# The modulation's matrix-vector products dealt to four column quadrants of the PE array

## The diff under test

The 16 matmuls of a slab no longer add into rows 0 and 1 of one accumulator. Matmul k = 4q + r writes rows 32q to 32q+31 of the bank, so that each of the four column quadrants q of the array adds up four of the sixteen partial products; r is the outer loop, so that neighbours go to different quadrants. The stationary operand is widened from 2 to 32 columns, 30 of them zero. VectorE copies 128 x 512 instead of 2 x 512, and the selection matmul has 128 rows instead of 2: its right operand `sel` has a one in rows 32q + v of column v, so that it transposes and adds up the four partial sums at once. GpSimd's set-up makes the new `sel` with four selections and clears the wider `csb`, and ScalarE's Silu waits for that.

```diff
--- before.py
+++ after.py
@@ -130,9 +130,9 @@
         identb = cbf(128)
         onesb = cbf(128)
         onesf = cf32(128)
-        sel = cf32(128)
+        sel = cf32(2)
         cvT = cf32(32).rearrange("p (k v) -> p k v", v=2)
-        csb = cbf(32).rearrange("p (k v) -> p k v", v=2)
+        csb = cbf(512).rearrange("p (k v) -> p k v", v=32)
         b_adaT = cf32(96).rearrange("p (m c) -> p m c", c=16)
         nvT = cf32(64).rearrange("p (m c) -> p m c", c=16)
         MODS = cf32(192).rearrange("p (m c v) -> p m c v", m=6, c=16, v=2)
@@ -161,7 +161,7 @@
         KCb = bf(28 * KB, 2048).rearrange("p (t f) -> p t f", f=1024)
         kb16 = bf(28 * KB, 2048).rearrange("p (t f) -> p t f", f=512)
         RING = 34 * KB
-        rtile = [f32(82 * KB + i * 2 * KB, 512)[0:2, :] for i in range(2)]
+        rtile = [f32(82 * KB + i * 2 * KB, 512) for i in range(2)]
         kcT = bf(86 * KB, NH * 512).rearrange("p (h t) -> p h t", t=512)
         VC = bf(94 * KB, 4096).rearrange("p (t f) -> p t f", f=1024)
         hT = bf(102 * KB, 16 * 1024).rearrange("p (k t) -> p k t", t=1024)
@@ -350,8 +350,12 @@
                             base=0, channel_multiplier=1).then_inc(*tick("pool", "ident"))
             G.memset(sel, 0.0).then_inc(*tick("pool", "zero_sel"))
             pool.wait_ge("pool", "zero_sel")
-            G.affine_select(out=sel, in_=sel, pattern=[[-1, 128]], compare_op=ALU.not_equal, fill=1.0,
-                            base=0, channel_multiplier=1).then_inc(*tick("pool", "sel"))
+            for q in range(4):
+
+                G.affine_select(out=sel, in_=sel, pattern=[[-1, 2]], compare_op=ALU.not_equal, fill=1.0,
+                                base=-32 * q, channel_multiplier=1).then_inc(*tick("pool", "sel", q))
+                pool.wait_ge("pool", "sel", q)
+            G.memset(csb, 0.0).then_inc(*tick("pool", "zero_csb"))
             G.memset(onesf, 1.0)
             G.memset(stats, 0.0).then_inc(*tick("pool", "consts"))
             for n, (key, parts) in enumerate(SLABS):
@@ -408,14 +412,17 @@
                 n = ADA_NO[(m, s)]
                 w, = slab_in_use(("ada", m, s))
                 ps = bank(n % 2, "dve", "ada", n)
-                for k in range(15):
-                    T.matmul(ps[0:2, :], lhsT=csb[:, k, :], rhs=w[:, k, :], start=(k == 0), stop=False)
-                T.matmul(ps[0:2, :], lhsT=csb[:, 15, :], rhs=w[:, 15, :], start=False, stop=True).then_inc(*tick("pe", "ada", n))
+
+                for r in range(4):
+                    for q in range(4):
+                        mm = T.matmul(ps[32 * q:32 * q + 32, :], lhsT=csb[:, 4 * q + r, :], rhs=w[:, 4 * q + r, :],
+                                      start=(r == 0), stop=(r == 3))
+                mm.then_inc(*tick("pe", "ada", n))
                 slab_done(("ada", m, s))
                 pe.wait_ge("dve", "ada", n)
                 ps = bank(2, "dve", "adaT", n)
                 for j in range(4):
-                    mm = T.matmul(ps[:, 2 * j:2 * j + 2], lhsT=rtile[n % 2][:, j * 128:(j + 1) * 128], rhs=sel[0:2, 0:2],
+                    mm = T.matmul(ps[:, 2 * j:2 * j + 2], lhsT=rtile[n % 2][:, j * 128:(j + 1) * 128], rhs=sel,
                                   start=True, stop=True)
                 mm.then_inc(*tick("pe", "adaT", n))
 
@@ -656,7 +663,8 @@
             act = Eng(nc.scalar, book)
             A = nc.scalar
             act.wait_ge("const", "all")
-            A.activation(out=csb, in_=cvT, func=AF.Silu).then_inc(*tick("act", "csb"))
+            act.wait_ge("pool", "zero_csb")
+            A.activation(out=csb[:, :, 0:2], in_=cvT, func=AF.Silu).then_inc(*tick("act", "csb"))
 
             def x_stats(g):
                 b, nt, _, _ = XG[g]
@@ -868,7 +876,7 @@
             def ada(m, s):
                 n = ADA_NO[(m, s)]
                 dve.wait_ge("pe", "ada", n)
-                V.tensor_copy(out=rtile[n % 2], in_=banks[BK[("ada", n)]][0:2, :]).then_inc(*tick("dve", "ada", n))
+                V.tensor_copy(out=rtile[n % 2], in_=banks[BK[("ada", n)]][:, :]).then_inc(*tick("dve", "ada", n))
                 dve.wait_ge("pe", "adaT", n)
                 for v in range(2):
                     src = banks[2][:, 0:8].rearrange("p (j v) -> p j v", v=2)[:, :, v]
```

## What the kernel has to compute

```python
def modulation(cvec, w_ada, b_ada):          # D_MODEL = 2048, N_MOD = 6
    m = (jax.nn.silu(cvec) @ w_ada + b_ada)[..., None, :]
    return jnp.split(m, N_MOD, axis=-1)
...
    sh1, sc1, g1, sh2, sc2, g2 = mods
    h = rms_norm(x, P['n_mix_pre']) * (1 + sc1) + sh1
    q, k, v, u, vb, ga, gb = in_projection(h, P)
    y = merge_branches(...)                  # attention, gMLP, gates, w_o
    x = x + g1 * rms_norm(y, P['n_mix_post'])
    return ffn_residual(x, sh2, sc2, g2, P)  # SwiGLU, D_FF = 5632
```

## Baseline

| | us |
|---|---|
| median of 3 runs | 2260.94 |
| lowest | 2257.91 |
| profiled execution, its own time | 2259.17 |
| profiled execution, span of the slowest core | 2258.1 |
| spans of the eight cores | 2243.4 to 2258.1 |
| PE busy (share of the span) | 1981.3 (88%) |
| DMA queue q0 (the slabs), share of 16 engines | 61.0% |

### Its profile

One profiled execution on the slowest core, in us unless ns is written; L12 is line 12 of the kernel. 1 busy time (PEld: TensorE's weight loads), 2 busy tenths in 40 slices (PEclk: granted clock), 3 DMA queues, 4 the chain that ended last, 5 costly groups with the idle time before them and its releaser, 6 DMA issues.

```text
span 2258.1 us, 22644 instructions; the slowest of 8 cores (2243.4 to 2258.1 us)
## 1 busy us (share of the span) xinstructions
PE 1981.3 (88%) x9280; PEld 927.9 (41%) x9280; DVE 443.9 (20%) x711; ACT 353.6 (16%) x663; POOL 139.8 (6%) x140
## 2 busy tenths in 40 slices
PE   2357999888998999999968899999999999999980
PEld 0134454432444444444444544444444444444430
DVE  0033111263233122121342200000100001000003
ACT  0044011244311100111131300000000001000000
POOL 1000000000000000000001010000000000000000
PEclk8668999979998999999989899999999999999995
DMA  9997786527785688874999555566665652746649
GB/s 144 197 204 108 105 136 115 98 37 110 115 120 86 98 114 118 118 112 66 196 229 128 109 75 75 77 78 78 79 79 78 78 83 34 128 71 119 103 148 336
DMA packets 245829, 258.72 MB, mean 115 GB/s; under 512 B 3936, under 2 KB 231264, under 8 KB 239840
## 3 DMA queue, kind: packets, MB, share of 16 engines
q0 software_dynamic: 228000, 195.31, 61.0%
q1 hardware_dynamic: 15424, 45.19, 6.3%
q10 hardware_dynamic: 2304, 16.78, 2.3%
HBM read 419.00 MB, written 29.36 MB: 199 GB/s over the span
## 4 chain that ended last, share of the span: by engine, by line
PE 84%; DMA 7%; DVE 4%; ACT 3%; issue 2%; SPq 0%; ACTq 0%; POOL 0%; DVEq 0%; POOLq 0%
PE bank L425 56%; PE bank L649 13%; PE bank L426 4%; DMA big<-w_ada 4%; PE bank L412 3%; PE bank L623 2%; DMA big<-y2s 1%; DMA big<-xin 1%; DVE big L983 1%; PE bank L434 1%; PE bank L522 1%; DMA y2s<-big 1%; PE bank L418 1%; ACT big L668 1%; PE bank L534 1%
## 5 line engine op out<-in xcount | busy, mean ns | idle before, releaser
L425 PE MATMUL bank<-big 128*128 128x512 bf16 (+1 forms) x5908 | 1344.9, 379 | 13.6 <-DVE big L926 6.8
L425 PEld LDWEIGHTS bank<-big 128*128 128x128 bf16 x5908 | 579.7, 98 | 705.8 <-issue 34.0
L649 PE MATMUL bank<-big 128*128 128x512 bf16 x1408 | 304.1, 379 | 0.0
L649 PEld LDWEIGHTS bank<-big 128*128 128x128 bf16 x1408 | 137.8, 98 | 166.5 <-issue 0.6
L412 PE MATMUL bank<-big 128*2 128x512 bf16 x360 | 94.1, 420 | 89.5 <-DMA big<-w_ada 89.5
L1142 DVE TENSOR_TENSOR big<-bank,big 128x512 bf16<-128x512 f32 x88 | 60.9, 692 | 546.8 <-PE bank L426 546.8
L426 PE MATMUL bank<-big 128*128 128x512 bf16 (+1 forms) x428 | 161.9, 378 | 0.0
L830 ACT ACTIVATE big<-bank 128x512 f32<-128x512 f32 x88 | 52.5, 597 | 547.7 <-PE bank L426 547.7
L412 PEld LDWEIGHTS bank<-big 128*2 128x2 bf16 x360 | 30.8, 90 | 147.5 <-issue 114.4
L777 ACT ACTIVATE big<-bank 128x512 bf16<-128x512 f32 x64 | 38.2, 597 | 313.1 <-PE bank L426 313.1
L871 DVE COPY big<-bank 2x512 f32<-2x512 f32 x24 | 16.3, 678 | 351.3 <-PE bank L413 351.3
(11 more groups left out here) (126 smaller groups left out, 857.6 us busy)
## 6 DMA issues: line engine op xcount, KB each, us to landing
big<-w_ada POOLq DMA_DIRECT2D x24, 2048.0 KB, 28.2
big<-w_in POOLq DMA_DIRECT2D x18, 2048.0 KB, 26.8
big<-w_gate POOLq DMA_DIRECT2D x22, 1024.0 KB, 10.6
big<-w_up POOLq DMA_DIRECT2D x22, 1024.0 KB, 14.7
big<-w_o POOLq DMA_DIRECT2D x8, 2048.0 KB, 23.8
big<-w_down POOLq DMA_DIRECT2D x8, 2048.0 KB, 15.5
big<-xin SPq DMA_DIRECT2D x2, 4096.0 KB, 36.7
big<-xin SPq DMA_DIRECT2D x8, 1024.0 KB, 19.1
```

The source lines that it names most:

```text
L425: T.matmul(ps, lhsT=lhs(k), rhs=rhs(k), start=(k == 0), stop=False)
L649: mm = T.matmul(ps[:, :], lhsT=actT[:, r0 + k, t * 128:(t + 1) * 128], rhs=w[:, k, :], start=(kk == 0 and k == 0), stop=(kk == 2 and k == ...
```

## A guess before measuring

Weight loads were taken to bound the first eight modulation slabs and TensorE the sixteen later ones, at about 2.0 us saved each. The sum was 2260.9 - 32 - 1 + 2 = 2230 us, range 2218 to 2256.

## Timing with the edit

Run time went down by 1.3%.

The changed kernel takes 2228.86 us in the median of 8 runs (2224.99 at the lowest), against 2258.78 us for the kernel before beside it: a ratio of 0.9867, 95% interval 0.9855 to 0.9879, or 30 us less.

What follows compares the result with a forecast made beforehand.

Steps and rivals of the forecast that it cites:

- What bounds the place: First eight modulation slabs wait for weights, 89.5 us, giving about 1 us; the sixteen later ones are TensorE-bound, giving 32 us.
- Why the matmuls became faster: In the late modulation slabs, four quadrants streaming at the same time need 0.86 us for four rounds; one matmul step was 0.215 us.
- What a group takes: Sixteen matmuls of a late slab: 1.5 to 1.8 us instead of 3.6, with weight loads in line at 1.35 us; saves about 2.0 us.
- the change of form: In each late slab's matmul group, changing the form of the matmuls was put at a few tenths of a microsecond.
- the wider selection: Selection loads in the modulation slabs have 128 rows instead of 2: 0 to 0.2 us a slab, at most 3 us.
- The copy was expected to stay as it was: Copy in each modulation slab: as long for 128 partitions as for 2, since its time goes with its 512 columns.
- What the weight ring takes back: Where the weight ring has little slack, savings can be lost in part; late slots come free only 2 us earlier; no loss sized.
- The way to the other side: Late slabs: quadrants don't overlap, matmuls keep 0.215 us, selection and form add 0.3 us a slab: 2266 us; no separate chance given.

## Afterwards

### Why the prediction held, and which of its steps did not

**What bounds the place: right but for the last stage.** The prediction said that the first eight modulation slabs wait for their weights and give nothing, and that the sixteen later ones stand in stretches that TensorE bounds. The projections start at 194.9 us before (mean of the cores) and at 194.9 on four cores and 198.2 on the others after; the wait for `w_ada` took the saved time up, 114.3 us in place of 89.5. In the stretch with the next six slabs every core gained 16 us (239.7 to some 223.3), which is six times 2.6 us and a little more. In the stretch with the last ten, four cores gained 29 us and four only 15: on these four, TensorE did not stay the only bound.

**Why the matmuls became faster: right.** The prediction said that matmuls in four column quadrants stream side by side. With all sixteen put in one quadrant, at the same stationary shape of 128 x 32, the group took 3.63 us instead of 1.05 and the kernel 2264.95 us instead of 2228.86, 1.0021 times the kernel before (1.0004 to 1.0039). This is the main cause of the measured 30 us: four matmuls of 512 columns stream at a time, so that four rounds of some 0.22 us (1.05 less the last matmul's 0.38, over three) replace sixteen. In the Trainium skill, the page TensorEngine Tiling (Array Packing), section Key Properties, says that different tiles can run their weight loads and matmuls in parallel; the trace agrees, with four matmuls in flight where one quadrant had one and the tail of the one before it.

**What a group takes: the term was mis-sized.** The prediction took 1.5 to 1.8 us for the sixteen, because it lined up sixteen weight loads of 84 ns. (These, with the tail of 0.38 us and a few tenths for the change of form, already add up to more than 1.7 us, so its lower end had no terms behind it.) The loads don't line up: loads of 97 ns at the median cover only 0.55 us of the group together. A late slab's loads and matmuls in the changed kernel, core 7:

```profile
945.25 0.55 PEld L418 LDWEIGHTS bank<-big 128*32 128x32 bf16 x16 [0.42 <-issue]
945.25 1.05 PE L418 MATMUL bank<-big 128*32 128x512 bf16 x16
```

The group takes 1.05 us, so a late slab gives 2.6 us and not 2.0, and sixteen give 42 us and not 32. The charges of the prediction against this, up to 3 us for the wider selection and a few tenths a slab for the change of form, came to nothing that shows: a selection takes 1.02 us before and after, and the first of the sixteen starts 0.31 us behind the last 128 x 128 matmul, before and after. The copy was expected to stay as it was, and grew by 12 ns.

**What the weight ring takes back: named, but not priced.** The prediction said that a part can be lost where the ring has little slack, and left it out of its sum. It is the largest term that the sum lacked: of the 42 us the chip kept 30, and in the last stretch the late cores took 14 us more than their partners (413.6 against 399.6). It cancels the error above: with the matmuls sized rightly and nothing for the ring, the sum would have been 2220 us. So the forecast of 2230 us came within 2 us of the measured time by luck: two errors of 10 us and more met. The range did not need that luck, as with either error alone the sum would have stayed within it (2220 or 2242 us). The place is the stage of the merge gates, behind attention and the gMLP, where `w_in` slabs alternate with slabs of `w_pa` and `w_pb` and six modulation slabs stand between them. The next `w_in` slab is issued when the one before it is used up, and is needed when one modulation slab and one `w_pa` or `w_pb` slab are through. GpSimd's timeline shows both ends, since it issues `w_pb` at the end of `w_pa`. Before, core 0, then after, core 7:

```profile
929.93 1.14 POOL L362 DMA_DIRECT2D big<-w_in  x1 [26.74 <-PE bank L426]
933.47 1.14 POOL L362 DMA_DIRECT2D big<-w_ada  x1 [2.40 <-PE bank L413]
949.45 0.87 POOL L362 DMA_DIRECT2D big<-w_pb  x1 [14.84 <-PE bank L426]
```

```profile
899.63 1.14 POOL L366 DMA_DIRECT2D big<-w_in  x1 [27.29 <-PE bank L433]
900.76 1.15 POOL L366 DMA_DIRECT2D big<-w_ada  x1
916.54 0.87 POOL L366 DMA_DIRECT2D big<-w_pb  x1 [14.63 <-PE bank L433]
```

The allowance was 19.5 us and is 16.9. The slab itself landed after 18.4 us on core 0 before, inside the allowance and so in no list of waits. In the changed kernel the chain that ended last on core 7 holds a `w_in` transfer again and again in this stage, as here:

```profile
848.77 3.24 PE bank L432 x15
...
852.77 18.29 DMA big<-w_in
871.05 0.25 issue
871.30 3.40 PE bank L432 x15
```

It is the faster modulation slab itself that shortened the allowance: what a slab gives beyond the slack of 1 us, the transfer takes. TensorE's waits for `w_in` add up to 9.7 to 13.5 us on the four late cores. Two runs show that this is the loss. With the six slabs of that stage put back in one quadrant, 15.5 us of TensorE time returned and the kernel lost only 5 us, to 2234.2 us, its waits for `w_in` gone but for 1.3 us on one core. With the `w_in` slabs of that stage cut to 12 of 16 row blocks, so that they land after 15.1 us or less in the median, the kernel took 2211.56 us, and all cores spent 398 to 401 us in the stretch where four had spent some 413.6. Cutting only the `w_ada` loads there took 11 us off in the median (2218.1 us) and left waits of 3.7 to 8.3 us.

**Why half of the cores.** After the change the late slabs are one core's of each pair (0 and 1, 2 and 3, 4 and 5, 6 and 7): they land after 17.8 to 18.6 us on cores 0, 2, 4 and 7 and after 14.2 to 14.6 us on their partners. In the Trainium skill, the page HBM Reference, in the lines under its title, says that this memory is shared between pairs of cores; the trace of the changed kernel agrees in that every pair has one slow and one quick partner, though it doesn't show that the sharing makes them so. Before, core 0 and core 1 already had 18.4 and 14.4 us, at no cost. Which partner it is changes from run to run. Why the partner that is late stays late was not tried.

**The way to the other side** was that the quadrants don't overlap, for 2266 us. With all sixteen in one quadrant nothing overlaps, and the kernel took 2264.95 us. That the numbers agree is chance: the 0.3 us a slab that made the difference between 2261 and 2266 do not show, since a late slab takes 5.6 us there as before (975.33 to 980.95). With the outputs in four quadrants the matmuls do overlap.

### What to carry to other kernels

Matmuls whose stationary operand has at most 32 columns can be dealt to the four column quadrants and added up by a matmul that is there anyway; that made a group of sixteen 3.5 times as fast here (3.63 to 1.05 us), and neither the copy nor a selection matmul grew by more than 12 ns. When work is taken out between the issue of a load and its use, hold the new allowance against the landing time of that load on every core, even where the trace lists no wait: 18.4 us of landing in 19.5 us of allowance was invisible before, and after it cost four cores 14 us against their partners. A gain in TensorE time counts at the rate of the slowest core: four cores gained some 46 us here (2251 to some 2204.5), the chip 30. What those four gained beyond sixteen times 2.6 us is told below, at the granted clock.

### What the runs showed that I had not expected

The order in which the program deals the sixteen matmuls to the quadrants doesn't matter: with four of one quadrant in a row, the group took 1.08 us against 1.05, and four were in flight from its first tenth of a microsecond, although matmuls of one quadrant don't overlap (3.63 us for sixteen). So matmuls were started ahead of others that stand before them in the program. This is inferred from the durations, since the rows don't name the quadrant of a matmul. In the Trainium skill, the page TensorE: Matmul & The Clock Gate, section The mechanism, says that matmuls start and end strictly in order; here the measurement differs, since in strict order only the three steps from one quadrant to the next are short, and twelve of 0.215 us and a last matmul of 0.38 make 3.0 us.

The granted clock rose, and what that was worth depends on the place. In the stretch from 60 to 120 us core 0 shows it at 0.64 of 2.4 GHz before, a mix of its levels of 1.2 and 2.4 GHz, and at 1.00 after, with TensorE busy for 16.3 and for 9.3 us of the 60:

```profile
60.00:120.00 60.00, 16.32 (x65) 0.64 1.07 211
```

```profile
60.00:120.00 60.00, 9.31 (x56) 1.00 1.08 211
```

The weights set the pace there (211 GB/s in both), so this rise gave nothing. Behind the late slabs TensorE sets the pace, and there it counts. Around the same late slab on core 1, before and then after (the first row of each is a stretch of 20 us, with the granted clock behind TensorE's busy time):

```profile
775.00:795.00 20.00, 18.96 (x84) 0.91 0.85 130
...
782.64 1.02 PE L418 MATMUL bank<-big 2*128 2x2 f32 x8 [1.04 <-DVE big L871]
783.59 2.84 PE L425 MATMUL bank<-big 128*128 128x512 bf16 x7
```

```profile
745.00:765.00 20.00, 18.93 (x104) 1.00 0.70 106
...
752.43 1.02 PE L425 MATMUL bank<-big 128*128 128x2 f32 x8 [1.07 <-DVE big L879]
753.32 1.67 PE L432 MATMUL bank<-big 128*128 128x512 bf16 x7
```

Before, the clock fell behind this slab, and seven 128 x 512 matmuls took 2.84 us; after, it stayed up, and seven took 1.67. Such falls became fewer. Added up over the stretch from attention to the last selection, microsecond by microsecond, as the busy share times what the clock lacked of 1.00, they cost 10.1 to 12.6 us on the cores before and 5.4 to 7.0 us on cores 1, 3, 5 and 6 after. That is an estimate from the rows of granted clock; it is some 5 us less, and it covers what these cores gained in the stretch beyond ten times 2.6 us (29.4 against 26). Why the clock fell less often was not tried. On the four slow cores the waits for `w_in` outweighed it.
